# Buffers of the last stage that wait only for what they overlap, and a regrouped end

## The edit

It has two parts. First, `mk7`, which makes the `Res` objects of `sg7` and `tt7`, no longer takes over the users of `sg6`, `xn6` and `junk6`; the one of `junk` takes over those of the activations and of `sg6`. Second, behind the main loop the order of the last two tiles' steps is another: the second half of tile 16 comes before the final scaling of tile 15, and the square of the first half comes behind the second half's sigmoid.

```diff
-    mk7 = lambda n=2: [Res().inherit(*allact, *Rsg6, *Rxn6, Rj6) for _ in range(n)]
+    mk7 = lambda n=2: [Res().inherit(*allact) for _ in range(n)]
     Rsg7 = [mk7(2), mk7(2)]; Rtt7 = [mk7(2), mk7(2)]
-    Rjunk = mk7(1)[0]
+    Rjunk = Res().inherit(*allact, *Rsg6)
...
-    def s7_b(t, h0=0, h1=2):
+    def s7_b(t, h0=0, h1=2, between=None):
...
         em.op("act", "activation", dict(out=sg7[i][:, cs], in_=flat(bg), func=AF.Sigmoid),
               reads=[Rps[bg + h] for h in rr], writes=[Rsg7[i][h] for h in rr])
+        if between is not None:
+            between()
...
     s7_b(LAST, 0, 1)
     s7_c1(LAST - 1)
+    s7_mm(LAST, (1,))
+    s7_b(LAST, 1, 2, lambda: last_sq(0))
+    last_sq(1)
     s7_c2(LAST - 1)
-    s7_mm(LAST, (1,))
-    last_sq(0)
-    s7_b(LAST, 1, 2)
-    last_sq(1)
```

## What the kernel has to compute

```python
x = x + (jax.nn.silu(gu[..., :D_FF]) * gu[..., D_FF:]) @ w_ffn_out
x = x + jax.nn.sigmoid(rmsnorm(x, g_ple) @ w_ple_gate) * (p_l @ w_ple)
...
y_prompt = rmsnorm(xp, g_final)
y_sample = rmsnorm(xs, g_final)
```

## The kernel as it stood

| | us |
|---|---|
| time, median of 3 runs | 981.04 (979.98 to 981.09) |
| time of the profiled execution | 980.72 |
| its span on the slowest core (core 2) | 979.2 |
| spans of the eight cores | 970.0 to 979.2 |
| TensorE busy, core 2 | 941.1 (96%) |
| VectorE, ScalarE, GpSimd busy | 447.7, 269.4, 254.6 |

### Profiler output for the unedited kernel

One profiled execution on the slowest core, in us unless ns is written; L12 is line 12 of the kernel. 1 busy time (PEld: TensorE's weight loads), 2 busy tenths in 40 slices (PEclk: granted clock), 3 DMA queues, 4 the chain that ended last, 5 costly groups with the idle time before them and its releaser, 6 DMA issues.

```text
span 979.2 us, 14991 instructions; the slowest of 8 cores (970.0 to 979.2 us)
## 1 busy us (share of the span) xinstructions
PE 941.1 (96%) x4984; PEld 456.6 (47%) x4984; DVE 447.7 (46%) x560; ACT 269.4 (28%) x546; POOL 254.6 (26%) x294
## 2 busy tenths in 40 slices
PE   7887999999999989999999999999999999998995
PEld 5533445554444534444444444444444444443442
DVE  3377654422222338626428224522632362164986
ACT  4552644322222224320110110011011101165543
POOL 1044454343333321010100110011211440057242
PEclk9898999999999999999999999999999999999998
DMA  8917535077233389662062353073935620025333
GB/s 268 319 59 150 100 39 49 11 98 85 27 28 27 42 187 282 146 71 27 6 71 22 44 60 27 1 81 28 142 46 71 63 46 1 1 59 120 135 135 130
DMA packets 138892, 80.93 MB, mean 83 GB/s; under 512 B 118895, under 2 KB 121583, under 8 KB 138800
## 3 DMA queue, kind: packets, MB, share of 16 engines
q0 software_dynamic: 77312, 38.35, 30.6%
q1 hardware_dynamic: 60832, 41.10, 15.5%
q10 hardware_dynamic: 672, 0.52, 0.2%
HBM read 87.71 MB, written 9.50 MB: 99 GB/s over the span
## 4 chain that ended last, share of the span: by engine, by line
PE 87%; DMA 4%; issue 3%; DVE 2%; POOL 1%; ACT 1%; DVEq 0%; POOLq 0%; SPq 0%; ACTq 0%
PE psum L90 87%; DMA t<-xp 3%; DVE t L90 2%; ACT t L90 1%; POOL t L90 1%; DMA t<-t 1%; POOL t L118 0%; DVEq L140 0%; DVEq L101 0%; POOLq L140 0%; ACTq L101 0%; SPq L118 0%; POOLq L101 0%; POOLq L117 0%; ACT L90 0%
## 5 line engine op out<-in xcount | busy, mean ns | idle before, releaser
L90 PE MATMUL psum<-t,t 128*128 128x512 bf16 (+2 forms) x4856 | 931.5, 355 | 25.0 <-DVE t L90 13.3
L90 PEld LDWEIGHTS psum<-t,t 128*128 128x128 bf16 x4856 | 447.1, 99 | 509.0 <-issue 37.5
L90 DVE TENSOR_TENSOR t<-psum,t 128x1024 f32<-128x1024 f32 (+5 forms) x375 | 315.6, 845 | 481.5 <-PE psum L90 431.9
L90 ACT ACTIVATE t<-psum 128x512 f32<-128x512 f32 (+6 forms) x288 | 149.6, 533 | 577.9 <-PE psum L90 572.1
L90 POOL TENSOR_TENSOR t<-t,t 128x1 f32<-128x1 f32 (+4 forms) x93 | 112.8, 1221 | 234.5 <-DVE t L90 176.4
L118 POOL DMA_DIRECT2D t<-w_ffn_in x44 | 38.8, 890 | 339.9 <-PE psum L90 339.5
L90 ACT ACTIVATE t<-t 128x1024 bf16<-128x1024 f32 (+6 forms) x158 | 95.5, 613 | 90.7 <-DVE t L90 67.8
L90 DVE SCALAR_TENSOR_TENSOR t<-t,t,t 128x512 f32<-128x512 f32 (+3 forms) x84 | 86.4, 1035 | 22.0 <-POOL t L90 7.9
L90 POOL TENSOR_TENSOR t<-t 128x526 f32<-128x526 f32 (+10 forms) x51 | 53.3, 1046 | 98.1 <-ACT t L90 92.9
L90 DVE TENSOR_TENSOR t<-t,t 128x1024 f32<-128x1024 f32 (+3 forms) x20 | 23.0, 1148 | 2.1
L90 ACT ACTIVATE t<-t,t 128x512 f32<-128x512 f32 (+2 forms) x21 | 14.0, 679 | 22.1 <-DVE t L90 22.1
(11 more groups left out here) (15 smaller groups left out, 20.0 us busy)
## 6 DMA issues: line engine op xcount, KB each, us to landing
t<-w_ffn_in POOLq DMA_DIRECT2D x44, 256.0 KB, 6.6
t<-xp SPq DMA_DIRECT2D x16, 512.0 KB, 15.0
t<-w_in SPq DMA_DIRECT2D x16, 512.0 KB, 15.5
t<-xp POOLq DMA_DIRECT2D x16, 512.0 KB, 5.5
yp<-t SPq DMA_DIRECT2D x16, 512.0 KB, 2.6
t<-w_in POOLq DMA_DIRECT2D x16, 256.0 KB, 7.6
t<-w_ffn_out POOLq DMA_DIRECT2D x4, 1024.0 KB, 12.6
t<-w_o POOLq DMA_DIRECT2D x1, 2048.0 KB, 15.7
```

What stands on the lines that cost most here:

```text
L90: fn = (lambda eng, meth=meth, kw=kw: getattr(eng, meth)(**kw))
```

## Expected

TensorE, busy 96% of the span, bounds the kernel; cores 2 and 3 end last. Core 2: 2.73 + 1.36 + 1.84 - 0.1 = 5.8 us off, so 973.4, plus 1.5 beyond the span: 974.9 us; range 973.7 to 976.6.

## On the chip

Faster: a run takes 0.64% less time than it did.

The changed kernel takes 975.15 us (median of 5 runs, 972.25 to 976.14), the kernel before 980.70 us (median of 5 runs, 979.98 to 981.09). The ratio is 0.9936 with a 95% interval of 0.9924 to 0.9948: 0.6% faster. The forecast was 974.9 us. Run once more in a later session, the changed kernel took 975.64 us, ratio 0.9950 (0.9932 to 0.9968). Some executions are 3% to 17% longer, with the cores of one die at a lower clock in the records, and every time and ratio in this document is of the other executions.

A forecast was written before the change was run, and what follows sets the result against it.

The forecast's parts named there:

- Step 1: Start of the last stage: TensorE's wait for the turn of tile 14 goes, 2.73 us on core 2, 2.75 on core 3.
- Step 2: Behind that wait: the low clock after TensorE's restart goes, regaining 1.36 us on core 2 and 1.62 on core 3.
- Step 3: First tiles of the last stage: earlier sigmoid, product and addition cost 0; product of tile 2 has 2.3 us margin.
- Step 4: End, last two tiles: second half's addition 1.84 us earlier on core 2, product 1.53 on core 3, less 0.1 charged.
- Rival A: Last stage: the wait goes but the clock does not come back, 976.3 us; chance 0.12.
- C: Start of the last stage: a new wait replaces the old, price up to 2.9 us, 977.8 us; chance 0.05.
- E: Start of the last stage: another semaphore holds the sigmoid, the wait stays, 979.0 us; chance 0.03.
- Rival B: Tail: the end gives little, as tile 15's scaling and store delay the last operations, 976.6 us; chance 0.08.
- D: Slower than before: VectorE queues at tile 0's scaling because turns become slower, 981.5 us or more; chance 0.02.

The follow-up runs named there:

- old or graded wait: Kernel before (980.70 us), only the end changed (979.06 us), and the changed kernel waiting for the turn of tile 13 (976.00 us) or tile 15 (981.80 us).
- the last version: Changed kernel with tile 14's final scaling behind the first half's addition and epsilon added early: 973.74 us, ratio 0.9932; again 974.01 us, ratio 0.9926.
- the long list: VectorE list of 1161 waits, as in the kernel before (980.70 us) and the kernel with only the end changed (979.06 us).
- the late GpSimd: Changed kernel with one more GpSimd multiplication (1.85 us) behind that of tile 16, into a buffer nobody reads: 976.50 us, run once.

## Review

### Why the prediction was right, point by point

The time came 0.25 us above the forecast, and the stretch from the last feed-forward addition on gave 5.78 us against a sum of 5.8. That both are so close is in part luck: the changed kernel's runs lie between 972.25 and 978.36 us, and in the sum an overrated end on core 2 is hidden by the median of eight cores. Core by core the stretch gave 5.3 us on core 2 and 5.9 on core 3. By its steps:

Step 1, the wait. Right in place, cause and size: 2.73 on core 2 and 2.75 on core 3 in the earlier trace rows, zero now on all cores, and the kernel with only `xn6` taken out shows that the turn was the cause. The table load was forecast at 893.7 to 893.8 for an addition at 890.42, 3.4 us behind it, and comes 3.35 behind it. From load to sigmoid it is 892.19 - 890.89 = 1.30 us, as it was, and here ScalarE had idled only 0.59 us ahead of the load. There is thus no drain of 1.38 us between load and sigmoid, nor room for one in the idle time in front of the load: by this trace a switch costs 1.3 us, half of the 2.66 us that the page "ScalarE: Activation LUTs" of the Trainium skill counts in its section "What ACT_TABLE_LOAD costs".

Step 2, the clock. Right: 77.59 - 73.21 - 2.74 = 1.64 us at the median, where I took 1.36 and 1.62. The difference to core 5, by which I had worked it out, left out the 0.16 us of the restart that core 5 paid too, so the clock itself is 1.48 of the 1.64.

Step 3, the cover. The cost of nothing was right, the margin wrong. The addition of tile 0 took 1.43 us instead of 1.23, within the 0.7 that I allowed. But "neither of these hangs on the sigmoid, so both stay" failed. GpSimd's load of p was held for 4.36 to 4.43 us on every core of the four profiles with an old or graded wait, and for 5.4 to 6.3 us on every core of the ten without one. With that the product of tile 2 ended at 906.84 and not at 905.8, where the forecast 908.7, moved by 2.9 us, would have it. The load waits for the turn of p for tile 8, and this turn is what comes late: SyncE issues it 9.13 to 9.18 us behind the last feed-forward addition in all fourteen profiles, it lands 2.3 us later in those four and 3.3 to 4.2 in the ten, and GpSimd goes on 0.53 us behind it in all. The queues between issue and landing, on core 7 after and core 2 before:

```profile
q8 instruction: 1, 0.02, 1.7%
...
t<-t SPq DMA_TRANSPOSE x1, 3.6
...
t<-t SPq DMA_TRANSPOSE x1, 2.3
```

On all 80 cores of the ten profiles one packet of 16 KB of instructions starts while this turn is under way, and the turn lands 1.0 to 1.3 us behind the packet's end; on the 32 cores of the four the packet starts only when the turn has landed, 12.2 to 16.9 us behind the addition instead of 10.2 to 11.3. So the step went wrong where it took the turn to be untouched by the sigmoid: with the early sigmoid a transfer of instructions comes earlier too and falls together with the turn. The 112 cores agree, but no run moved the packet alone, and which engine it is for isn't shown.

Step 4, the end. The mechanism was right: the halves took 2.18 us, and I had 0.79 + 1.41 = 2.20. Its size on core 2 was too large. I forecast a tail of 9.5 to 9.7 us there and it is 10.3. Two things were mis-sized. First, the start of the first half's product against TensorE's end: it has two values in all these profiles but those of the last version, about -0.16 and about 0.4 us, and core 2 stood at the first before and at the second after. The 0.58 us between them are the wait of VectorE for GpSimd's power in front of the scaling of tile 14: where GpSimd's pair for that tile takes 0.88 us (core 2 before) and not 1.97 (core 3), it falls away. The second of the pair and VectorE's addition start within some hundredths of a us of each other there, so it seems to be a race. Before, cores 0 to 2 stood there and paid with 4.04 us for the halves, since the scaling of tile 15 then waited instead. So what I counted as 1.84 on core 2 and 1.53 on core 3 is 1.27 and 1.57 once the offset is taken in: on core 2 from -0.16 + 4.04 to 0.44 + 2.18. Second, the landing of the last stores, which I had charged with 0 and a bound of 0.5: on core 2 the span ends 3.0 us behind the last issue instead of 2.5, the median over the cores rose by 0.35, and by the comparison above it is not shown that the store of tile 15 has to do with it. That store itself landed 2.6 to 2.7 us behind its issue, as the earlier trace rows has it, and not 3.2: that estimate was from a fit for DMAs that GpSimd issues, and SyncE issues this one. VectorE's shorter list gives 0.35, which I did not know of. The scaling beside GpSimd's first one-column operation costs what I had charged, 0.1: the operation took 0.23 us instead of 0.19, and "sums" is 3.14 with the new end against 3.03 with the old (3.49 against 3.38 with the long list).

Rival A (the clock not regained), C (a new wait) and E (another semaphore) did not occur, and the reading for C was sound, as the late GpSimd shows, with less than half the margin. Rival B, part of the end lost, happened at the landing of the last stores and was paid back by the list. D took it for granted that no turn would become slower; one did, by 1.0 to 1.9 us, and the margin covered it.

### What to carry to other kernels

When a buffer is laid over older ones, let it wait for the users of exactly the bytes that it covers: one name too many in such a list put a DMA from another chain in front of ScalarE and cost 2.74 us of TensorE and 1.6 behind it (the clock and the restart). When two things hold one instruction, moving either alone brings little or nothing (0.34 and 0 us here, 1.55 together), so judge such moves in pairs. And measure a gain of a few us from a fixed instruction inside the trace, on all cores; the whole time of the changed kernel lay between 972.25 and 978.36 us, which is more than the whole gain.

### What the runs showed of the hardware that was not expected

- A TensorE wait of 0.91 us cost no clock on any core; one of 2.74 us cost 1.4 to 1.7 us on seven of eight; one of 4.6 us cost 1.4 to 1.7 us on three cores and 2.1 to 2.6 on five. A restart costs 0.16 us besides.
- Four waits that hold nothing, 70 us ahead, made VectorE start 0.35 us later behind GpSimd at the end of the program (3.49 us instead of 3.14).
- The span ended 2.53 to 2.86 us behind the issue of the last store where a DMA packet of 8 KB of instructions was over before that issue, and 2.88 to 3.67 us where it ended 0.5 us or more behind it.
- A turn landed 2.3 us behind its issue on all 32 cores on which no packet of instructions (16 KB) ran beside it, and 3.3 to 4.2 us on all 80 on which one did; GpSimd waited 4.4 and 5.4 to 6.3 us for it.
